# Index queries and index key as one strip of eight row-block units

### What is the reference?

```python
h = rmsnorm_2(x, mix_norm[l])
z = h @ w_in[l]                       # 256 x 1024 by 1024 x 2632
u = z[..., OFF_POOL:OFF_Q]
q = z[..., OFF_Q:OFF_K].reshape(B, S, ATTN_HEADS, HEAD_DIM)
k = z[..., OFF_K:OFF_V].reshape(B, S, ATTN_HEADS, HEAD_DIM)
v = z[..., OFF_V:OFF_QI].reshape(B, S, ATTN_HEADS, HEAD_DIM)
qi = z[..., OFF_QI:OFF_KI].reshape(B, S, IDX_HEADS, IDX_DIM)
ki = z[..., OFF_KI:OFF_WI]
wi = z[..., OFF_WI:IN_COLS]
qi = apply_rope(qi, cos_i, sin_i)
ki = apply_rope(rmsnorm_2(ki, idx_k_norm[l])[:, :, None, :], cos_i, sin_i)[:, :, 0]
```

### Which lines change?

The 512 columns of the index queries and the 72 behind them are one range of 584 columns. Each of its eight row blocks is one unit, loaded in three pieces of 3, 3 and 2 row blocks. For each row block and token tile two pieces of 292 columns are multiplied, into four banks (0, 2, 6, 7). The transposes of X come behind the strip, in banks 4, 5, 1, 3, and the last two of them wait for the key sums. ScalarE and VectorE round and subtract up to the sixth unit ahead of the key sums and the last two behind them, and one unit of q in place of two ahead of the copies' and norms' end.

```diff
-            for o in range(0, width, 1024):
-                self.all.append((name, o, min(1024, width - o)))
+            step = NI if name in INDEX else 1024
+            for o in range(0, width, step):
+                self.all.append((name, o, min(step, width - o)))
...
-    out += ["kv_k0", f"fo{NPAIR - 1}", "kv_k1", "kv_k2", "qi0", "qi1", "kw"]
+    out += ["kv_k0", f"fo{NPAIR - 1}", "kv_k1", "kv_k2", *INDEX]
...
-XTB = (4, 5, 6, 7)
+ZIB = ((0, 2), (6, 7))
+XTB = (4, 5, 1, 3)
...
-            for h in range(2):
-                rows128(f"qi{h}", w_2, 2048, 512, 4 * h, 4)
-            rows128("kw", w_2, 2560, NZ - 2560, 0, 8)
+            for n, k0, nk in zip(INDEX, (0, 3, 6), (3, 3, 2)):
+                rows128(n, w_2, 2048, NI, k0, nk)
...
# ScalarE
-            hi_to(ik + 7 + AHEAD)
+            hi_to(ik + 8 + AHEAD)
             for t in range(NT):
...
                 act(KS[:, t, :], ps[(1, 3)[t]][:, :], ACT.Copy).then_inc(s_ks, 1)
+            hi_to(S.end["zi2"] - 1)
             hi_to(S.first["q0"])
-            hi_to(S.first["q0"] + 1)
...
-            z_out("qi1", 2048, 512, (0, 2), "qi")
             for t in range(NT):
...
-                act(Z[:, t, 2560:NZ], ps[(1, 3)[t]][:, 0:NZ - 2560], ACT.Copy, scale=rs[:, t:t + 1]).then_inc(s_z, 1)
+                for n in range(2):
+                    c = 2048 + NI // 2 * n
+                    act(Z[:, t, c:c + NI // 2], ps[ZIB[t][n]][:, 0:NI // 2], ACT.Copy, scale=rs[:, t:t + 1]).then_inc(s_z, 1)
...
# VectorE
-            lo_to(ik + 7 + AHEAD)
+            lo_to(ik + 8 + AHEAD)
+            lo_to(S.end["zi2"] - 1)
             ve.wait_ge(s_c3, 16 * LOADS3)
...
             lo_to(S.first["q0"])
-            lo_to(S.first["q0"] + 1)
...
# TensorE
-            strip(("qi0", "qi1"), (0, 2), OP_MIX, 0, per=2)
+            for k, u in enumerate(range(S.first["zi0"], S.end["zi2"])):
+                te.wait_ge(*split(u))
+                te.wait_ge(s_al, OP_MIX + k + 1)
+                for t in range(NT):
+                    for n in range(2):
+                        h, l = parts(u, slice(NI // 2 * n, NI // 2 * n + NI // 2))
+                        ins = exact(ps[ZIB[t][n]][:, 0:NI // 2], AH[:, k, P * t:P * t + P], AL[:, k, P * t:P * t + P], h, l,
+                                    k == 0, k == 7)
+                    if k == 7 and t == 0:
+                        ins.then_inc(s_t0, 1)
+                ins.then_inc(s_un, 1)
             for i in range(4):
+                if i == 2:
+                    te.wait_ge(s_ks, 10)
                 for k in range(4 * (i % 2), 4 * (i % 2) + 4):
                     ins = tr(ps[XTB[i]][:, P * (k % 4):P * (k % 4) + P], XC[:, k, P * (i // 2):P * (i // 2) + P], ident[:, :])
                 ins.then_inc(s_xp, 1)
-            u, w72 = S.first["kw"], NZ - 2560
-            te.wait_ge(*split(u))
-            te.wait_ge(s_ks, 10)
-            for t in range(NT):
-                for k in range(8):
-                    hi, lo = parts(u, slice(w72 * k, w72 * k + w72))
-                    ins = exact(ps[(1, 3)[t]][:, 0:w72], AH[:, k, P * t:P * t + P], AL[:, k, P * t:P * t + P], hi, lo, k == 0, k == 7)
-                ins.then_inc(s_t0 if t == 0 else s_un, 1)
...
                 if i == 2:
                     te.wait_ge(s_kn, 5)
+                    te.wait_ge(s_z, 4)
                     heads_turned(KS, (6, 7))
```

More of the change, by code:

```diff
@@ L21 @@
 NZ = 2632
+NI = NZ - 2048
 SLOTS = 8
@@ L24 @@
 UNITS = 8
+TURN = 6
 AHEAD = 3
@@ L114, in pooled @@
         return self.all[u][0] in POOLED
+INDEX = ("zi0", "zi1", "zi2")
 POOLED = ("pool0", "pool1", "attn0", "attn1", "wq0", "wq1", "wo0", "wo1")
@@ L124, in split_order @@
         out += [f"fg{i + 1}", f"fo{i}", f"fu{i + 1}"]
-    out += ["kv_k0", f"fo{NPAIR - 1}", "kv_k1", "kv_k2", "qi0", "qi1", "kw"]
+    out += ["kv_k0", f"fo{NPAIR - 1}", "kv_k1", "kv_k2", *INDEX]
     out += [f"{w}{h}" for w in ("q", "k", "v", "u", "pool", "attn", "wq", "wo") for h in "01"]
-    width = {"kw": 8 * (NZ - 2560), "kv_k0": 1024, "kv_k2": 1024}
+    width = {"zi0": 3 * NI, "zi1": 3 * NI, "zi2": 2 * NI, "kv_k0": 1024, "kv_k2": 1024}
     return [(n, width.get(n, 2048)) for n in out]
-T0 = {n: i + 1 for i, n in enumerate(("u1", "kvv", "kvk", "qi", "kw", "q", "k", "v", "u",
+T0 = {n: i + 1 for i, n in enumerate(("u1", "kvv", "kvk", "zi", "q", "k", "v", "u",
                                       "attn0", "attn1", "wq", "wo0", "wo1"))}
@@ L677, in _ @@
                     po.wait_ge(s_hi, u + 1)
-                    po.tensor_tensor(W.low(name)[:, o:o + w], W.view(name)[:, o:o + w], HI[:, (u + 1) % UNITS, 0:w].bitcast(F32),
+                    po.tensor_tensor(W.low(name)[:, o:o + w], W.view(name)[:, o:o + w], HI[:, (u + TURN) % UNITS, 0:w].bitcast(F32),
                                      ALU.subtract).then_inc(s_lp, 1)
@@ L711, in hi_to @@
                         ac.wait_ge(s_un, i - UNITS + 1)
-                    act(HI[:, (i + 1) % UNITS, 0:w], W.view(name)[:, o:o + w], ACT.Copy).then_inc(s_hi, 1)
+                    act(HI[:, (i + TURN) % UNITS, 0:w], W.view(name)[:, o:o + w], ACT.Copy).then_inc(s_hi, 1)
                     done[0] += 1
@@ L985, in _ @@
             ac.wait_ge(s_rs, 4)
-            z_out("qi1", 2048, 512, (0, 2), "qi")
             for t in range(NT):
                 if t == 0:
-                    ac.wait_ge(s_t0, T0["kw"])
+                    ac.wait_ge(s_t0, T0["zi"])
                 else:
-                    ac.wait_ge(s_un, S.end["kw"])
-                act(Z[:, t, 2560:NZ], ps[(1, 3)[t]][:, 0:NZ - 2560], ACT.Copy, scale=rs[:, t:t + 1]).then_inc(s_z, 1)
+                    ac.wait_ge(s_un, S.end["zi2"])
+                for n in range(2):
+                    c = 2048 + NI // 2 * n
+                    act(Z[:, t, c:c + NI // 2], ps[ZIB[t][n]][:, 0:NI // 2], ACT.Copy, scale=rs[:, t:t + 1]).then_inc(s_z, 1)
             for t in range(NT):
-                ac.wait_ge(s_z, 2 + t + 1)
+                ac.wait_ge(s_z, 2 * t + 2)
                 act(scq[t][:, 0:64], Z[:, t, 2560:2624], ACT.Square).then_inc(s_ha, 1)
@@ L1224, in lo_to @@
                         ve.wait_ge(s_hi, i + 1)
-                        tt(W.low(name)[:, o:o + w], W.view(name)[:, o:o + w], HI[:, (i + 1) % UNITS, 0:w].bitcast(F32),
+                        tt(W.low(name)[:, o:o + w], W.view(name)[:, o:o + w], HI[:, (i + TURN) % UNITS, 0:w].bitcast(F32),
                            ALU.subtract).then_inc(s_lo, 1)
@@ L1592, in head_recip @@
                 ve.reciprocal(st[:, c0:c0 + 16], st[:, c0:c0 + 16]).then_inc(s_kn, 1)
-            head_turned(2048, 8, rope[:, 0], rope[:, 1], 0, s_hqi)
+            head_turned(2048, 8, rope[:, 0], rope[:, 1], 2, s_hqi)
             head_cosine(2048, 8, rope[:, 0], 4, s_hqi)
@@ L1979, in parts @@
                 name, o, w = S.all[u]
-                return HI[:, (u + 1) % UNITS, 0:w][:, x], W.low(name)[:, o:o + w][:, x]
+                return HI[:, (u + TURN) % UNITS, 0:w][:, x], W.low(name)[:, o:o + w][:, x]
             def split(u):
```

### Where does the old version spend its time?

How to read it: one execution, slowest core, us unless ns; L and a number is a source line. 1 busy time by engine, 2 the same in 40 slices (tenths; PEclk the granted TensorE clock), 3 DMA queues, 4 the chain that set the end, 5 groups by cost and what they waited for, 6 DMA issues and landing times.

```text
span 771.6 us, 13134 instructions
## 1 busy us (share of the span) xinstructions
PE 710.7 (92%) x5455; PEld 562.0 (73%) x5456; DVE 361.6 (47%) x718; ACT 325.4 (42%) x690; POOL 61.5 (8%) x72
## 2 busy tenths in 40 slices
PE   5789899999999999999999999997999999879786
PEld 3685677897999999999978777786765555344352
DVE  3459957636644555544478579533441111010011
ACT  2356635635434444333556896667331111001011
POOL 1400002000000002000000009072000000000000
PEclk9899999979999999999988999999999999889998
DMA  9998979418666654434654436567879999999996
GB/s 341 352 407 323 370 271 311 148 49 316 235 242 239 242 196 169 165 137 153 218 164 141 146 110 226 164 218 287 319 314 424 420 420 420 421 420 420 420 409 215
DMA packets 75683, 211.44 MB, mean 274 GB/s; under 512 B 7463, under 2 KB 34245, under 8 KB 61798
## 3 DMA queue, kind: packets, MB, share of 16 engines
q1 hardware_dynamic: 74578, 209.91, 72.1%
q0 software_dynamic: 800, 0.63, 0.5%
q10 hardware_dynamic: 244, 0.03, 0.0%
HBM read 209.51 MB, written 1.05 MB: 273 GB/s over the span
## 4 chain that ended last, share of the span: by engine, by line
PE 66%; DMA 12%; DVE 10%; ACT 6%; SPq 3%; issue 2%; ACTq 0%; DVEq 0%
PE ps L1974 10%; PE ps L1975 9%; PE ps L1976 9%; PE ps L2699 6%; PE ps L1987 4%; PE ps L1988 4%; PE ps L1989 4%; DMA ring<-in_expert_w_gate_dram 4%; DMA ring<-in_expert_w_up_dram 4%; DVE YT L1341 3%; PE ps L2668 3%; DVE ring_low L1225 3%; SPq L457 3%; PE ps L2741 3%; PE ps L2710 2%; DMA ring<-in_w_in_dram 2%
## 5 line engine op out<-in xcount | busy, mean ns | idle before, releaser
L1225 DVE TENSOR_TENSOR ring_low<-ring,HI 128x1024 fp32r<-128x1024 f32 (+1 forms) x119 | 142.0, 1237 | 28.9 <-ACT HI L712 28.9
L712 ACT ACTIVATE HI<-ring 128x1024 fp32r<-128x1024 f32 (+1 forms) x135 | 133.5, 1056 | 27.4 <-DMA ring<-in_w_in_dram 27.4
L1974 PE MATMUL ps<-AH,HI 128*128 128x256 f32 x320 | 90.1, 282 | 0.3 <-DVE Z L1492 0.3
L1976 PE MATMUL ps<-AH,ring_low 128*128 128x256 f32 x320 | 89.5, 280 | 0.0
L1975 PE MATMUL ps<-AL,HI 128*128 128x256 f32 x320 | 89.5, 280 | 0.0
L2699 PE MATMUL ps<-ring,ZM 128*32 128x256 f32 x880 | 72.7, 419 | 11.9 <-DMA ring<-in_expert_w_up_dram 9.6
L1974 PE MATMUL ps<-HI,AH 128*128 128x512 f32 (+1 forms) x176 | 71.1, 404 | 2.1 <-DVE ring_low L1225 1.0
L1975 PE MATMUL ps<-ring_low,AH 128*128 128x512 f32 (+1 forms) x176 | 68.6, 390 | 0.0
L1987 PE MATMUL ps<-AH,HI 128*128 128x256 f32 x192 | 58.8, 306 | 8.1 <-DVE AL L1311 6.1
L2699 PEld LDWEIGHTS ps<-ring,ZM 128*32 128x32 f32 x880 | 34.4, 119 | 39.8 <-DMA ring<-in_expert_w_up_dram 13.8
L1974 PEld LDWEIGHTS ps<-AH,HI 128*128 128x128 f32 x320 | 60.1, 188 | 3.1 <-issue 2.5
(11 more groups left out here) (394 smaller groups left out, 1293.2 us busy)
## 6 DMA issues: line engine op xcount, KB each, us to landing
ring<-in_expert_w_up_dram SPq DMA_DIRECT2D x28, 1024.0 KB, 24.7
ring<-in_expert_w_gate_dram SPq DMA_DIRECT2D x27, 1024.0 KB, 26.2
ring<-in_expert_w_down_dram SPq DMA_DIRECT2D x24, 1024.0 KB, 23.9
ring<-in_w_ffn_in_dram SPq DMA_DIRECT2D x20, 1024.0 KB, 7.0
ring<-in_w_in_dram SPq DMA_DIRECT2D x18, 1024.0 KB, 5.7
ring<-in_ada_w_dram SPq DMA_DIRECT2D x16, 1024.0 KB, 9.2
ring<-in_w_ffn_out_dram SPq DMA_DIRECT2D x11, 1024.0 KB, 7.3
ring<-in_ada_w_dram SPq DMA_DIRECT2D x16, 512.0 KB, 10.4
```

Source lines behind the costliest of these rows:

```text
L712: act(HI[:, (i + 1) % UNITS, 0:w], W.view(name)[:, o:o + w], ACT.Copy).then_inc(s_hi, 1)
L1225: tt(W.low(name)[:, o:o + w], W.view(name)[:, o:o + w], HI[:, (i + 1) % UNITS, 0:w].bitcast(F32), ALU.subtract).then_inc(s_lo, 1)
L1974: mm(dst, lh, rh, start=start, stop=False)
L1976: return mm(dst, ll, rh, start=False, stop=stop)
```

### What were the times without the change?

| | |
|---|---|
| median of 3 runs | 766.88 us (764.1 to 772.07) |
| profiled execution | 773.37 us |
| its span | 771.6 us |
| TensorE matmul busy | 710.7 us, 92% |
| VectorE busy | 361.6 us, 47% |
| ScalarE busy | 325.4 us, 42% |
| DMA, mean rate | 274 GB/s |
| granted TensorE clock, mean | 0.956 |

### What was expected?

TensorE was taken as the limit where the change acts. A q strip starting 3.3 us later, less about 1.5 us from the clock, gave 1.8 us slower: 766.9 + 1.8, or 769 us, range 763 to 775.

### Did it help?

New time over old: 1.006, so slower.

The changed kernel takes 772.41 us (median of 42 runs, 767.87 to 780.24) and the kernel before 766.91 us (42 runs, 760.87 to 776.27). The ratio is 1.006, with a 95% interval of 1.0039 to 1.008: slower by 0.6%, 4.6 us (3.0 to 6.1). The medians of all runs lie 5.5 us apart. Slow executions, more than 1.5% above the quickest of their kernel, are left out of the ratio (six of the changed kernel's, 779.65 us and more), and both profiled executions of the kernel before (773 us) are such slow ones. The profiled execution took 768.24 us, its span is 766.4 us. That of the kernel before took 773.37 us, more than its median, so the two spans are not compared. The stage in question is compared instead, counted from the first matmul of the index strip.

A forecast was written before the change was run, and what follows sets the result against it.

The forecast's parts named there:

- The rival: Both-orders follow-up: the form itself, more and smaller ScalarE and VectorE operations or a lower clock, costs time; ratio 1.004 or more.
- The 96 matmuls of 292 columns save 4.6 us, at 0.134 us each: Index strip on TensorE: 12.9 us in place of 11.0 and 6.5 us, part of the saving from the clock.
- One wait inside the strip, 2.5 us before the seventh row block, and the strip's end 18.3 us behind its start: Index strip: seventh unit ready near 408.6 us, behind key sums and copies, TensorE there near 406; strip ends near 411.8.
- The q strip starts 3.3 us later: Behind the index strip: transposes, X copies and first q subtraction lose their cover; start near 417 us in place of 413.7.
- The low clock at its start goes and gives back 1.5 us: Start of the q strip: the earlier low clock may be gone, giving back about 1.5 us.
- Sum 1.8 us, 3.3 less 1.5: Whole kernel: 1.8 us slower, reaching the end because nothing behind has slack for long; 769 us.
- the two kinds of wait: TensorE waits for the seventh index unit, 2.5 us, and for transposes, X copies and first q subtraction behind the strip.

### Why the kernel got slower, as predicted, and by how much

**What costs.** The kernel got slower because the transposes of X, the copies of X and the norms behind them lost the short matmuls that had covered them, and because the index remainders came too late for TensorE. The new form by itself is cheaper on TensorE, but these two give back more than it saves. The two strips, of 512 and of 72 columns, took 11.76 + 6.70 = 18.46 us before. As one strip the same columns took 13.38 us in the run in which VectorE and ScalarE made the index remainders one for each row block: 5.1 us less, 1.3 us of it because 13 matmuls of 72 columns had run at the lower clock before. In the changed kernel the strip takes 17.57 us, because four row blocks wait for their remainders, 4.2 us in all. The transposes of X and what hangs on them then stand uncovered behind the strip: from the start of the transposes to the q strip 4.49 us pass, where the transposes alone took 1.67 us before. The q strip starts at 22.06 us behind the first index matmul in place of 20.13 (-0.89 in the strips, +2.82 behind them), loses 0.43 us more up to the key-head transposes, and at the first pooled product, the end of the stage looked at, the kernel is 2.3 us behind.

**What shows that it is the order.** Changing only where the index units are rounded and subtracted took 2.5 us off the stage in the trace (78.47 to 75.95 us; 769.0 us timed against 772.4, which the intervals alone would not part). The clock was lower for 3.4 us in both of these traces, so it doesn't make the difference. Moving only the X transposes behind the 72-column matmuls, in the kernel before and with all its old matmuls, made it 1.5% slower (1.0106 to 1.0195), more than the change itself. The rival, that more and smaller pieces cost more, is refuted by the traces: the pieces' starts are 0.134 us apart, the strip without its waits takes less than the two strips before, and over the whole stage VectorE is busy for 60.0 us against 59.4 and ScalarE for 61.9 against 61.7. The times don't refute it: with the index units made one for each row block and two q units made ahead of the X copies, the kernel took 769.1 us, still 1.0039 of the kernel before (1.0 to 1.0079), and in its trace TensorE waited for 5.6 us in all at the q strip. The edit had put the wait elsewhere.

**The chain behind the X copies.** In the changed kernel and in the four kernels that were made from it by moving work, the q unit (a piece of the q weights, two row blocks long) that is subtracted behind the wait for the sums of squares reached TensorE 6.3 us after the X copies had ended:

| kernel | X copies end | first q matmul that waited for it | distance |
|---|---|---|---|
| changed | 20.75 | 27.05 (second unit) | 6.30 |
| index units rounded and subtracted one for each row block | 16.57 | 22.87 (second unit) | 6.30 |
| the same, with two transpose groups ahead of the last row block | 16.20 | 22.49 (second unit) | 6.29 |
| index units one for each row block, and two q units ahead of the copies | 19.39 | 25.70 (third unit) | 6.31 |
| two q units ahead of the copies | 20.76 | 27.06 (third unit) | 6.30 |

Before, the copies ended at 14.95 us, behind the 512-column strip and under the 72-column matmuls, and two q units were ready ahead of that chain: TensorE did not wait for the third. Now they end at 20.75 us with one unit ahead. That is also why a q strip that started 2.4 us earlier, with the copies where they were, brought nothing (775.0 us).

**The steps of the prediction.**
- *The 96 matmuls of 292 columns save 4.6 us, at 0.134 us each.* Right: the steps are 0.134 us, and in the strip without waits 5.1 us were saved. The Trainium skill, "TensorE: Matmul & The Clock Gate", section "Back-to-back issue gap", gives columns / 2.4 plus 2.5 ns for an isolated matmul at full clock, by which an estimate is 124 ns for 292 columns and 32 ns for 72. The trace agrees within 8% for 292 and not at all for 72, where three matmuls started every 0.334 us, 0.111 us each; by that formula joining the strips would have saved nothing. The same section says that the formula gives too little for few columns and names 81 ns for 128 in a stream with weight loads; the 0.111 us for 72 lie above that too.
- *One wait inside the strip, 2.5 us before the seventh row block, and the strip's end 18.3 us behind its start.* The place was right; the wait was 1.7 us and the strip took 17.6 us. That the third, fourth and fifth row blocks would wait too, 2.6 us together, was missed: with one unit for each row block, the two subtractions within VectorE's loop come too late, where before a unit held two row blocks. This is the step that failed. The forecast has TensorE at the seventh row block at 406 us, 12.5 us behind the first index matmul; by its own 0.134 us that place is reached after 72 matmuls, 9.6 us, and the wait would have been 5.4 us. In the trace TensorE came there after 12.5 us, but because of the three waits that the forecast doesn't have. So it was by luck that the two agree.
- *The q strip starts 3.3 us later.* It was 1.9 us. The strip ended 0.7 us earlier than forecast, and from its end to the q strip 4.5 us passed, not 5.2.
- *The low clock at its start goes and gives back 1.5 us.* It did not: the clock fell again in the new q strip, after TensorE had been idle from 405.1 to 407.6 us, and the second unit waited. From its start to the key-head transposes the q strip took 10.64 us against 10.21.
- *Sum 1.8 us, 3.3 less 1.5.* The traces have 2.3 us, the timed runs 4.6 us (3.0 to 6.1). That the sum comes so near to the traces is luck in part: the q strip's start was taken 1.4 us too late, and the clock was credited with 1.5 us that never came. The direction, the two kinds of wait and the range (763 to 775, measured 772.4) held; the size was too small.

**What stays open.** Why the timed runs show some 2 us more than the traces. Both traces of the kernel before are of executions that took 773 us, above its median of 767, and both have the lower clock for about 7 us in this stage. In the first of them this cost 3.2 us by the distances between starts: 1.3 us in the 72-column matmuls, and 1.9 us in the q strip, whose first nine matmuls took 3.99 us where 0.229 us each would be 2.06. If this fall is missing in the quicker executions of the kernel before, and the changed kernel's own isn't missing in its quicker ones, it would more than close the gap; no trace of a quick execution of the kernel before is at hand. The recorded mean clocks fit: the 20 quickest of the 56 executions of the kernel before for which the clock is on record (761.2 to 764.4 us) have 0.968 to 0.973, the two traced ones 0.956 and 0.957, and none of the changed kernel's 44 is above 0.968. Where in the kernel these differences lie is not shown. Outside this stage, where the work is the same, the traced execution of the changed kernel took 687.9 us and those of the kernel before 695.4 and 695.1 us, so executions differ by more there than the change is worth. The kernels made from the changed one lie 2.8 to 5.5 us higher against the kernel before by the timed ratios than by the traces, which fits too, but doesn't show it. No run made the joined strip faster than the kernel before, so that it can be is not shown.

### What carries over to other kernels?

Before short matmuls are merged away, look at what the other engines do beneath them: here they covered a chain of copies and norms behind the transposes, and when they went the chain lay bare. Where a unit becomes smaller, the places at which other engines make it ready have to be set anew, one for each use. An operation in a fixed list is worth where it stands behind its last wait: measure the distance from the event that starts such a chain to its first user, and compare edits by when that event comes.

### What was not expected of the hardware?

A matmul of 72 columns takes nearly as long as one of 256: they start 0.111 us apart against 0.118 us at full clock. And the clock fell to 1.2 GHz during them though TensorE had no gap. In the kernel before TensorE was busy for 11.69 of the 11.80 us of the 512-column strip, 16 transposes followed and then the 72-column matmuls, all without a gap: three of these matmuls took 0.334 us until 410.75 us, and 0.64 us from 410.89 us on:

```profile
410.53 0.28 PE L1976 MATMUL ps<-HI,AL 128*128 128x72 f32 x1
410.64 0.28 PE L1974 MATMUL ps<-HI,AH 128*128 128x72 f32 x1
...
411.10 0.41 PE L1974 MATMUL ps<-HI,AH 128*128 128x72 f32 x1
411.31 0.41 PE L1975 MATMUL ps<-ring_low,AH 128*128 128x72 f32 x1
```

With the transposes moved behind them it fell at about 402 us, here after a wait of 1.32 us ahead of the first. While the 292-column strips ran the granted clock stayed at 1.00, in the changed kernel too, where up to 1.56 us were waited between row blocks.
